# Hybrid decoder block on eight cores: gate transposes and two output pairs placed elsewhere in TensorE's order

## The diff under test

Only the list of steps changes. The fifth half-tile of transposes, `tok 4`, moves from before the last eighth of a tile of values to between the gate units `rg 0` and `rg 1`. Output unit 6 moves from before the last tile of values to behind it, where unit 7 stood, and unit 7 to between the second read-out and the second y transposes, ahead of unit 9. Unit 10 goes from ahead of these transposes to behind them, the second seed from behind the last state to just ahead of them, and the sixth state step to inside the last tile of values. The split of unit 13 loses its place behind the transposes and follows unit 10 as the general rule has it.

```diff
@@ -58,15 +58,15 @@
-    + own("pw", 0, 1) + [("pgain",), ("pwout",), ("V", 1, 1, 0, 2), ("turn", 7), ("keys",), ("V", 1, 1, 2, 7), ("tok", 4), ("V", 1, 1, 7, 8)]
-    + own("rg", 0, 1) + [("level", 0), ("state", 1, 1), ("V", 1, 2, 0, 4), ("level", 1), ("V", 1, 2, 4, 8), ("level", 2)]
+    + own("pw", 0, 1) + [("pgain",), ("pwout",), ("V", 1, 1, 0, 2), ("turn", 7), ("keys",), ("V", 1, 1, 2, 8)]
+    + own("rg", 0) + [("tok", 4)] + own("rg", 1) + [("level", 0), ("state", 1, 1), ("V", 1, 2, 0, 4), ("level", 1), ("V", 1, 2, 4, 8), ("level", 2)]
     + own("rg", 2, 3, 4) + [("state", 1, 2), ("tok", 5), ("V", 1, 3, 0, 4), ("level", 3), ("V", 1, 3, 4, 8), ("level", 4)]
     + own("rg", 5, 6, 7) + [("rgout",), ("state", 1, 3), ("V", 1, 4, 0, 4), ("level", 5), ("V", 1, 4, 4, 8)]
     + out(0, 1, 2) + [("state", 1, 4), ("level", 6), ("V", 1, 5, 0, 4), ("level", 7), ("V", 1, 5, 4, 8)]
     + out(3, 4, 5) + [("state", 1, 5), ("level", 8), ("V", 1, 6, 0, 6), ("read", 0), ("V", 1, 6, 6, 8)]
-    + out(6) + [("state", 1, 6), ("rms", 0), ("V", 1, 7, 0, 6), ("yturn", 0), ("V", 1, 7, 6, 8)]
-    + [("seed", 0)] + out(7) + [("state", 1, 7), ("seed", 1)] + out(8) + [("read", 1), ("rms", 1)] + out(9, 10) + [("yturn", 1), ("split", OUT[13])]
-    + out(11, 12, 13) + [("res", 0)] + out(14, 15)
+    + [("rms", 0), ("V", 1, 7, 0, 4), ("state", 1, 6), ("V", 1, 7, 4, 6), ("yturn", 0), ("V", 1, 7, 6, 8)]
+    + [("seed", 0)] + out(6) + [("state", 1, 7)] + out(8) + [("read", 1), ("rms", 1)] + out(7, 9) + [("seed", 1), ("yturn", 1)]
+    + out(10, 11, 12, 13) + [("res", 0)] + out(14, 15)
```

## The program it belongs to

```python
h = rmsnorm(x, norm_g)
proj = jnp.einsum('btd,de->bte', h, w_in)        # pool_in, pool_gate, q, f_logit, i_in, rec_gate
y_pool = causal_multiscale_pool(pool_in, pool_w, pool_scale) * jax.nn.silu(pool_gate)

f = lb + (1.0 - lb) * jax.nn.sigmoid(f_logit.astype(jnp.float32))
rec = hgrn2_chunked(heads(jax.nn.silu(q)), heads(1.0 - f), heads(i_in), heads(jnp.log(f)))
# per head: S_t = diag(f_t) S_{t-1} + k_t v_t^T,  o_t = S_t^T q_t
rec = rec * lax.rsqrt(jnp.mean(rec * rec, axis=-1, keepdims=True) + EPS)
y_rec = rec * rec_norm_g * jax.nn.silu(rec_gate)

y = jnp.concatenate([y_pool, y_rec], axis=-1)
x = x + jnp.einsum('bte,ed->btd', y, w_out)
return rmsnorm(x, final_norm_g)
```

## The kernel as it stood

| | |
|---|---|
| times of two executions | 305.51 and 348.21 us, median 326.86 us |
| the profiled execution | 305.32 us, span of its slowest core 303.5 us |
| spans of the eight cores | 302.0 to 303.5 us |
| mean granted TensorE clock | 0.995 to 0.998 of full |
| PE busy | 294.7 us, 97% |
| DVE busy | 198.7 us, 65% |
| ACT busy | 133.0 us, 44% |
| granted clock, 290.00 to 298.40 us | 1.00 |

### Profiler output for the unedited kernel

The page is one execution under the profiler, slowest core; times in us unless marked ns, Lnnn a source line. Parts: engine busy times, 40 slices in busy tenths (PEclk is TensorE's granted clock), DMA queues, the critical chain, the costliest instruction groups (busy, mean ns, idle before and its releaser), DMA issues. The chain is left out here.

```text
span 303.5 us, 3900 instructions; the slowest of 8 cores (302.0 to 303.5 us)
## 1 busy us (share of the span) xinstructions
PE 294.7 (97%) x1554; PEld 251.6 (83%) x1554; DVE 198.7 (65%) x230; ACT 133.0 (44%) x159; POOL 1.3 (0%) x8
## 2 busy tenths in 40 slices
PE   7899999999999999999999999999999999999993
PEld 7788888888888888888888888878888889888872
DVE  0699929978997457386365667595475856524583
ACT  2999356222526435535554423334041540504562
POOL 0000000000000000001000000000000000000000
PEclk9999999999999999999999999999999999999998
DMA  6993580232026373374574422452433428252151
GB/s 139 331 321 120 182 248 23 79 130 70 0 77 201 138 207 126 91 248 137 163 210 145 131 69 69 135 192 72 159 104 106 121 86 281 97 178 71 51 157 69
DMA packets 12833, 42.00 MB, mean 138 GB/s; under 512 B 1552, under 2 KB 2832, under 8 KB 12816
## 3 DMA queue, kind: packets, MB, share of 16 engines
q1 hardware_dynamic: 12528, 41.24, 43.0%
q10 hardware_dynamic: 288, 0.52, 0.9%
HBM read 41.23 MB, written 0.52 MB: 138 GB/s over the span
## 5 line engine op out<-in xcount | busy, mean ns | idle before, releaser
L521 DVE TENSOR_TENSOR w_lo<-w_raw,w_hi 128x1024 fp32r<-128x1024 f32 x55 | 66.8, 1223 | 49.8 <-ACT w_hi L347 48.6
L347 ACT ACTIVATE w_hi<-w_raw 128x1024 fp32r<-128x1024 f32 x55 | 58.1, 1058 | 44.4 <-DMA w_raw<-w_units 11.1
L858 PE MATMUL BW<-v_hi,h_hi 128*128 128x512 f32 x128 | 51.9, 406 | 0.0
L858 PE MATMUL BW<-v_lo,h_hi 128*128 128x512 f32 x128 | 50.0, 391 | 0.0
L858 PE MATMUL BW<-v_hi,h_lo 128*128 128x512 f32 x128 | 49.9, 390 | 0.0
L400 ACT ACTIVATE v_pre<-BW,rin 128x512 f32<-128x512 f32 x14 | 9.6, 688 | 57.4 <-PE BW L858 57.3
L858 PEld LDWEIGHTS BW<-v_lo,h_hi 128*128 128x128 f32 x128 | 24.0, 188 | 5.3
L858 PEld LDWEIGHTS BW<-v_hi,h_lo 128*128 128x128 f32 x128 | 24.1, 189 | 4.3
L858 PEld LDWEIGHTS BW<-v_hi,h_hi 128*128 128x128 f32 x128 | 24.1, 188 | 4.2
L381 ACT ACTIVATE FS<-FS 128x1024 f32<-128x1024 f32 x8 | 8.5, 1061 | 20.3 <-DVE FS L570 20.2
L580 DVE TENSOR_TENSOR_SCAN FS<-FS,zero 128x896 f32<-128x896 f32 x8 | 16.2, 2020 | 0.3
(11 more groups left out here) (191 smaller groups left out, 531.2 us busy)
## 6 DMA issues: line engine op xcount, KB each, us to landing
w_raw<-w_units SPq DMA_DIRECT2D x63, 512.0 KB, 4.5
rinB<-gains SPq DMA_DIRECT2D x3, 512.0 KB, 4.8
w_raw<-w_first SPq DMA_DIRECT2D x7, 192.0 KB, 10.5
kT<-x_t SPq DMA_DIRECT2D x2, 512.0 KB, 9.0
v_own<-x_t SPq DMA_DIRECT2D x1, 512.0 KB, 10.8
S<-x_t SPq DMA_DIRECT2D x1, 512.0 KB, 9.8
Q<-x_t SPq DMA_DIRECT2D x1, 512.0 KB, 11.2
tok<-x_t SPq DMA_DIRECT2D x1, 512.0 KB, 12.7
```

Of the source, the lines that this page charges most:

```text
L347: act.activation(split_target(unit, w_hi, v_hi), raw(n), ACT.Copy).then_inc(hi_ready, 1)
L521: dve.tensor_tensor(split_target(unit, w_lo, v_lo), raw(n), split_target(unit, w_hi, v_hi).bitcast(f32), ALU.subtract).then_inc(lo_ready, 1)
L858: mm = pe.matmul(BW[:, t % 2 * HALF:(t % 2 + 1) * HALF], x[:, k, tile], w[:, cols], start=(k == 0 and i == 0), stop=(k == KT - 1 and i == ...
```

## Timing with the edit

The kernel now needs 1.5% more time.

The changed kernel takes 310.04 us (median of 7 runs, 309.72 to 310.33), where the kernel before takes 305.49 us beside it: a ratio of 1.015, 95% interval 1.0137 to 1.0163. So it is slower by 4.55 us, inside the 2% that counted as no change, but clear of the noise.

A forecast was written before the change was run, and what follows sets the result against it. The prediction took TensorE, busy 97% of the span, to bound the kernel, with no work added or removed. It summed 305.3 + 1.0 (gate transposes) + 1.9 (the end) = 308.2 us, range 306.0 to 310.8.

The forecast's parts named there:

- likeliest case: Whole kernel: waits move while the granted clock stays full, giving 308.2 us; slower but within 2%, chance 0.93.
- the way to over 2% slower: Waits of 3.9 us let the granted clock halve over the last 8 us, giving about 316 us; chance 0.06.
- The wait ahead of the output units: Ahead of output unit 10: TensorE waits 2.5 us for VectorE's second seed behind two splits; +1.9 us at the end.
- The gate transposes: Ahead of the first level: copies queue behind a split on ScalarE and VectorE; level starts 209.5 instead of 208.54, +1.0 us.

## Afterwards

### Why the prediction had the waits right and the time too low

The prediction gave 308.2 us with a range of 306.0 to 310.8; 310.04 us was measured. The range held, and so did "slower, but within 2%". But the forecast slowdown of 2.9 us from the profiled 305.3 us was too small: it is 4.55 us, and a slowdown of 1.5% with an interval of 1.37 to 1.63% is a real one. The likeliest case priced the waits and left out what they do to TensorE's clock.

**Main cause.** 3.56 us of the 4.55 us come from the new order of the output units, with the seeds and a state step that move with them: with these alone moved, the kernel took 309.04 us against 305.48 us. They cost that through one wait of TensorE, 2.4 us long on all eight cores, and through the slower matmuls behind it. VectorE performs its steps in the order of the list. The second seed, an addition of half of x to the output's accumulator that the next output unit needs, now stood behind the low parts of two splits. On the slowest core these two end at 292.53, the seed at 293.13, and TensorE stood idle for 2.39 us. With the seed ahead of the two splits that wait vanished: the unit started right behind the y transposes, at 290.04. The Trainium skill, page "Perfetto Trace Analysis", section "Tensor Engine Instruction (MATMUL, LD_WEIGHTS)", calls the execution queues of the other engines, VectorE's among them, strictly first in, first out; the trace agrees, as the seed's input was ready when unit 7 ended, near 288.6, and it ran at 292.44.

**The step that failed: the clock.** The prediction reckoned the last six output units at full clock in the likeliest case, 1.36 us each or 8.2 us, and kept the clock's fall for the way to over 2% slower, at 8 us and a small chance. Both were off. The fall belonged to the likeliest case: behind the wait of 2.4 us it came on six of eight cores of the profiled execution, and the time is that of the slowest core. Its size was much smaller than feared, since it passed: on the slowest core the granted clock read 0.50 from 294 to 297 us, 0.66 and 0.65 as means of the two halves of 293.0 to 298.0 us, and 1.00 from there. The six units took 10.03 us on that core and 8.44 us on a core whose clock stayed full, so 1.6 us. The kernel's time loses a little less, since the cores start their work at different times: a core whose clock stayed full spans 307.1 us, the slowest 308.5 us. Filling the wait with ten unused matmuls kept the clock full on all cores and brought the time from 310.04 to 308.72 us, so 1.3 us. The Trainium skill, page "TensorE: Matmul & The Clock Gate", Part 1, has a clock of two levels, 1.2 and 2.4 GHz, granted by how busy the engine was shortly before; the readings of 0.50 and 1.00 and the run with the filler bear that out.

**The wait ahead of the output units.** The prediction said 2.5 us of wait and a net loss of 1.9 us at the end with the clock full. The wait was 2.4 us on all cores. The net loss was about 2.3 us: with the wait filled the whole change took 308.72 us, and the gate transposes alone 306.37 us. Part of the difference is the price of a unit. The chain of the kernel before, from which the prediction took 1.36 us, has 5.72 us for four units, 1.43 us each, and at full clock the last six took 8.44 us and not 8.2. The mechanism held, and the term was 0.4 us short.

**The gate transposes.** These are the transposes moved to between two gate units; the step after them, the first level of the tree, needs both copies of their result. The prediction said +1.0 us: the two copies queue behind a split on each engine, with one gate unit of cover, and the level starts at 209.5. It started at 209.58 after a wait of 1.33 us, the transposes' own wait of 0.29 us was gone, and the move alone cost 0.9 us (306.37 against 305.48 us). Putting the copies ahead of the split took 1.1 us off the changed kernel. Right, in mechanism and in size. This wait of 1.33 us let no core's clock fall.

**The sum.** 0.9 us by the gate transposes, about 2.3 us by the seed's wait and 1.3 us by the clock make 4.5 us. The last two are differences between medians of four to ten executions, and good to some tenths.

**What the prediction did not see.** A second wait was hidden behind the first. With the seed early the kernel took 308.36 us instead of the 306.4 us expected, since TensorE now waited up to 1.5 us for the weights of one of the last two output units: the splits that free the buffers for the last transfers had moved later, and closer together. With those transfers cut to an eighth (a kernel whose output is not the block's) it took 306.33 us. So taking the seed out of the way alone gives back 1.7 us, and 3.7 us with both. The length of this wait differed between cores, from 0.2 to 1.5 us, as the slowest transfer took from 4.1 us on one core to 5.7 us on another to land; why these differ, no run tells. On one of the cores that waited 1.5 us the granted clock fell to 0.52 for the last matmuls as well, against the expectation that it would stay full.

### What to carry to other kernels

Where several engines walk one list of steps, moving a step of TensorE moves the splits and copies tied to it on the other engines too: for each wait, count what now stands in the helper's queue ahead of the one operation that releases it, and what transfers are asked for later. An idle gap on a busy TensorE is to be priced twice, with its own length and with the slower matmuls that may follow, and on eight cores with the worst core, not the typical one. When a wait is taken away, look for the next one before promising its whole length.

### What the runs showed of the hardware

A wait of 2.4 us ahead of the last six output units was enough to lower the granted clock on some cores and not on others: 6 of 8 in the changed kernel's profile, 3 of 8 with the output order alone, 1 of 8 with the copies of the gate transposes ahead of the split. These are counts of one execution each. The last kernel's profiled execution has one core over 306 us, another execution of it has four, so the counts say nothing of a difference between the kernels. Each time the fall cost 1.4 to 1.7 us where it came (9.89 to 10.08 us for 36 matmuls that take 8.42 to 8.46 us elsewhere). Waits of 1.3 us at the first level of the tree left the clock of all eight cores at 1.00. With the second seed early, a wait of 1.50 us was followed by a granted clock of 0.52 over the last 0.9 us of matmuls on one core, and one of 1.51 us on another core was not. With ten matmuls inside the gap of 2.4 us, no core fell. What decides which core falls, these runs do not show.
